# Score levels joined four blocks at a time in the second recurrent layer of a fused three-layer kernel

## What was changed

The seven levels become: the diagonal at r = 5; three block pieces at r = 6, 8 and 10 (`HG_BLOCKS`) with s = 1, 4 and 16; the halves of a 128-token tile at r = 11. Steps r = 7 and r = 9 have no piece of the younger pair.

A block piece handles groups of four blocks of s tokens: block 0's keys meet the queries of blocks 1, 2 and 3, block 1's those of 2 and 3, block 2's those of 3, each with its own decay product. `hw` holds the queries in eight slots of s tokens per group of four blocks, and slots 1 to 6 are the six variants that the piece needs, so one matmul streams 192 of 256 columns. VectorE makes the variants (`hg_variants`), then the next block size's ranked queries (one product over three slots, and ScalarE copies the fourth, `hg_move`), two products on the keys `hk`, and three predicated copies with masks `pick` of 192 columns. `low_banks` joins banks 0 and 1 for the output of four matmuls at 256-column distance. `yg` at r = 14 moves ahead of the younger pair's pieces in VectorE's list. The constants grow by 192 columns.

```diff
-C_DIST = C_PICK + len(LEVELS) * P // 2
+C_DIST = C_PICK + 3 * 192 + P // 2
...
+HG_BLOCKS = (6, 8, 10)
...
-            QK = sb("QK", [P, 2, 2, 2 * T], stack=ph)
+            hk = sb("hk", [P, 2, 2 * T], stack=ph)
+            hw = sb("hw", [P, 2, 4 * T], stack=ph)
...
-        SB = [ctx.enter_context(nc.psum_tensor(f"bank{i}", [P, 512], F32)) for i in range(4)]
+        low_banks = ctx.enter_context(nc.psum_tensor("bank01", [P, 1024], F32))
+        SB = [low_banks[:, 0:512], low_banks[:, 512:1024]]
+        SB += [ctx.enter_context(nc.psum_tensor(f"bank{i}", [P, 512], F32)) for i in (2, 3)]
...
+        def ranked(p, n):
+
+            if n == 3:
+                return q0[:, p % 2, :].rearrange("p (m b c) -> p m b c", b=2, c=64)
+            return hw[:, n % 2, :].rearrange("p (m c r) -> p m c r", c=4, r=4 ** n)[:, :, 0:2, :]
...
-            def hg_levels(p, k):
-
-                par, s = p % 2, LEVELS[k - 1]
-                if k == 1:
-                    pe.wait_ge(hg_gated, p + 1)
-                    if p > 0:
-                        pe.wait_ge(hg_cross, p)
-                        pe.wait_ge(hg_picked, 7 * p)
-                else:
-                    pe.wait_ge(hg_level, 7 * p + k - 1)
-                    pe.wait_ge(hg_picked, 7 * p + max(k - 2, 1))
+            def hg_diagonal(p):
+
+                pe.wait_ge(hg_q, p + 1)
+                if p > 0:
+                    pe.wait_ge(hg_cross, p)
+                for u in range(4):
+                    last = pe.matmul(SB[0][:, u * P:(u + 1) * P], tokens_of(hk, p % 2, u // 2, u % 2), tokens_of(q0, p % 2, u // 2, u % 2),
+                                     start=True, stop=True)
+                last.then_inc(hg_level_mm, 1)
+
+            def hg_blocks(p, n):
+
+                s = 4 ** n
+                pe.wait_ge(hg_ranked, 5 * p + n + 1)
+                pe.wait_ge(hg_picked, 5 * p + n + 1)
+                for u in range(4):
+                    six = hw[:, n % 2, u * T:(u + 1) * T].rearrange("p (m c) -> p m c", c=8 * s)[:, :, s:7 * s]
+                    last = pe.matmul(low_banks[:, u * T:u * T + 192], tokens_of(hk, p % 2, u // 2, u % 2), six, start=True, stop=True)
+                last.then_inc(hg_level_mm, 1)
+
+            def hg_halves(p):
+
+                pe.wait_ge(hg_ranked, 5 * p + 4)
+                pe.wait_ge(hg_picked, 5 * p + 4)
+                for u in range(4):
+                    last = pe.matmul(SB[0][:, u * 64:(u + 1) * 64], tokens_of(hk, p % 2, u // 2, u % 2), tokens_of(q0, p % 2, u // 2, u % 2)[:, 64:P],
+                                     start=True, stop=True)
+                last.then_inc(hg_level_mm, 1)
+
...
+
+                pe.wait_ge(hg_ranked, 5 * p + 5)
+                pe.wait_ge(hg_picked, 5 * p + 5)
...
-                pe.wait_ge(hg_picked, 7 * p + 7)
...
-                    if 5 <= r < 12:
-                        hg_levels(p, r - 4)
+                    if r == 5:
+                        hg_diagonal(p)
+                    if r in HG_BLOCKS:
+                        hg_blocks(p, HG_BLOCKS.index(r))
+                    if r == 11:
+                        hg_halves(p)
                 for p in range(HH // 2):
...
+            def hg_move(p, n):
+
+                s = 4 ** n
+                act.wait_ge(hg_ranked, 5 * p + n + 1)
+                if n > 0:
+                    act.wait_ge(hg_level_mm, 5 * p + n + 1)
+                act.activation(ranked(p, n + 1)[:, :, :, 0:s], hw[:, n % 2, :].rearrange("p (m b c) -> p m b c", b=2, c=8 * s)[:, :, :, 0:s],
+                               ACT.Copy).then_inc(hg_moved, 1)
+                settle(hg_moved)
...
+                    if r + 1 in HG_BLOCKS:
+                        hg_move(p, HG_BLOCKS.index(r + 1))
...
-            def both(par, s):
-
-                q = QK[:, par, :, :]
-                return bass.AP(q.tensor, q.offset + s, [list(q.ap[0]), [2 * T - s, 2], [2 * s, T // s], [1, s]])
-
-            def both_decays(p, s):
-
-                f = decays(p, s)
-                return bass.AP(f.tensor, f.offset, [list(f.ap[0]), [1, 2], [2, T // s], [0, s]])
+            def pairs(p, s):
+
+                link(vec.tensor_reduce(decays(p, 2 * s), decays(p, s).rearrange("p (n t) -> p n t", t=2), AX_X, ALU.mult))
+
+            def spread(f, n):
+
+                return f.unsqueeze(len(f.shape)).broadcast_to([*f.shape, n])
+
+            def hg_variants(p, n):
+
+                s = 4 ** n
+                eight = hw[:, n % 2, :].rearrange("p (n c r) -> p n c r", c=8, r=s)
+                f = decays(p, s).rearrange("p (n t) -> p n t", t=4)
+                next_two = hw[:, n % 2, :].rearrange("p (n h c r) -> p n h c r", h=2, c=4, r=s)[:, :, :, 2, :]
+                link(vec.tensor_tensor(next_two, eight[:, :, 4:6, :], spread(f[:, :, 1:3], s), ALU.mult))
+                return vec.tensor_tensor(eight[:, :, 3, :], eight[:, :, 6, :], spread(f[:, :, 1], s), ALU.mult)
 
             def hg_gate(p):
 
                 vec.wait_ge(hg_decay, 2 * p + 2)
                 vec.wait_ge(hg_q, p + 1)
+                link(vec.tensor_tensor(ranked(p, 0), q0[:, p % 2, :].rearrange("p (m b r) -> p m b r", b=2, r=1),
+                                       decays(p, 1).rearrange("p (m b r) -> p m b r", b=2, r=1), ALU.mult))
+                link(hg_variants(p, 0), hg_ranked)
+                pairs(p, 1)
+                pairs(p, 2)
+
+            def hg_diagonal(p):
+
+                vec.wait_ge(hg_level_mm, 5 * p + 1)
                 if p - 1 > 0:
-                    vec.wait_ge(hg_cross_mm, p - 1)
-                vec.tensor_tensor(QK[:, p % 2, 0, :], q0[:, p % 2, :], decays(p, 1), ALU.mult).then_inc(hg_gated, 1)
-                settle(hg_gated)
-
-            def level(p, k):
-
-                s, par = LEVELS[k - 1], p % 2
-                vec.wait_ge(hg_level_mm, 7 * p + k)
-                qk = both(par, s)
-                vec.tensor_tensor(qk, qk, both_decays(p, s), ALU.mult).then_inc(hg_level, 1)
-                settle(hg_level)
-                if k == 1:
-                    if p - 1 > 0:
-                        vec.wait_ge(hg_o, p - 1)
-                    link(vec.copy_predicated(four(AA[:, par, :]), all4(ident).bitcast(I32), four(SB[0][:, :])))
-                o = AA[:, par, :].rearrange("p (u m t r) -> p u m t r", u=4, t=2, r=s)[:, :, :, 1, :]
-                m = pick[s].rearrange("p (m r) -> p m r", r=s).unsqueeze(1).broadcast_to([P, 4, 64 // s, s])
-                vec.copy_predicated(o, m, SB[k % 2][:, 0:256].rearrange("p (u m r) -> p u m r", u=4, r=s)).then_inc(hg_picked, 1)
+                    vec.wait_ge(hg_o, p - 1)
+                vec.copy_predicated(four(AA[:, p % 2, :]), all4(ident).bitcast(I32), four(SB[0])).then_inc(hg_picked, 1)
                 settle(hg_picked)
-                if s < 64:
-                    link(vec.tensor_reduce(decays(p, 2 * s), decays(p, s).rearrange("p (n t) -> p n t", t=2), AX_X, ALU.mult))
-                if k == 1:
+
+            def hg_blocks(p, n):
+
+                s, par = 4 ** n, p % 2
+                f = decays(p, s).rearrange("p (m b t) -> p m b t", b=2, t=4)
+                three = hw[:, n % 2, :].rearrange("p (m b c) -> p m b c", b=2, c=8 * s)[:, :, :, s:4 * s]
+                if n > 0:
+                    vec.wait_ge(hg_level_mm, 5 * p + n + 1)
+                link(vec.tensor_tensor(ranked(p, n + 1)[:, :, :, s:4 * s], three, spread(f[:, :, :, 0], 3 * s), ALU.mult))
+                if n < 2:
+                    vec.wait_ge(hg_moved, 3 * p + n + 1)
+                    link(hg_variants(p, n + 1))
+                vec.wait_ge(hg_level_mm, 5 * p + n + 2)
+                keys = hk[:, par, :].rearrange("p (n t r) -> p n t r", t=2, r=s)[:, :, 0, :]
+                link(vec.tensor_tensor(keys, keys, spread(decays(p, s).rearrange("p (n t) -> p n t", t=2)[:, :, 1], s), ALU.mult))
+                keys = hk[:, par, :].rearrange("p (n t r) -> p n t r", t=2, r=2 * s)[:, :, 0, :]
+                if n == 2:
+                    vec.wait_ge(hg_moved, 3 * p + 3)
+                link(vec.tensor_tensor(keys, keys, spread(decays(p, 2 * s).rearrange("p (n t) -> p n t", t=2)[:, :, 1], 2 * s), ALU.mult), hg_ranked)
+                if n == 0:
                     free("qf", p)
+                a = AA[:, par, :].rearrange("p (u m c) -> p u m c", u=4, c=4 * s)
+                got = low_banks[:, :].rearrange("p (u c) -> p u c", u=4)[:, :, 0:192].rearrange("p u (m c) -> p u m c", c=6 * s)
+                mask = pick[s].rearrange("p (m c) -> p m c", c=6 * s).unsqueeze(1).broadcast_to([P, 4, 32 // s, 6 * s])
+                link(vec.copy_predicated(a[:, :, :, s:4 * s], mask[:, :, :, 0:3 * s], got[:, :, :, 0:3 * s]))
+                link(vec.copy_predicated(a[:, :, :, 2 * s:4 * s], mask[:, :, :, 3 * s:5 * s], got[:, :, :, 3 * s:5 * s]))
+                link(vec.copy_predicated(a[:, :, :, 3 * s:4 * s], mask[:, :, :, 5 * s:6 * s], got[:, :, :, 5 * s:6 * s]), hg_picked)
+                if n < 2:
```

(80 more changed lines are left out.)

4 lines of the change are left out of this document (1 added, 3 removed).

## The program it belongs to

```python
def hgrn2_recurrence(q, k, v, logf):
    # S_t = diag(f_t) S_{t-1} + k_t v_t^T,  o_t = S_t^T q_t
    ...
    b = jnp.cumsum(logf, axis=-2)
    ...
        decay = jnp.exp(jnp.where(incl, b_i[..., :, None, :] - b_i[..., None, :, :], -jnp.inf))
        attn = jnp.einsum("bhtd,bhsd,bhtsd->bhts", q_i, k_i, decay)
        o_i = (jnp.einsum("bhtd,bhde->bhte", q_i * jnp.exp(b_i), state)
               + jnp.einsum("bhts,bhse->bhte", attn, v_i))
```

## Baseline

| | us |
|---|---|
| median of 3 runs | 1013.06 (1012.61 to 1018.04) |
| profiled execution | 1022.64 |
| its span | 1020.9 |
| TensorE busy | 979.0 (96%) |
| VectorE busy | 427.4 (42%) |
| ScalarE busy | 502.8 (49%) |
| GpSimd busy | 670.8 (66%) |
| level matmuls (L849), 448 instructions | 58.8 |

### One profiled run, no edit

One profiled execution on the slowest core, in us unless ns is written; L12 is line 12 of the kernel. 1 busy time (PEld: TensorE's weight loads), 2 busy tenths in 40 slices (PEclk: granted clock), 3 DMA queues, 4 the chain that ended last, 5 costly groups with the idle time before them and its releaser, 6 DMA issues.

```text
span 1020.9 us, 17978 instructions
## 1 busy us (share of the span) xinstructions
PE 979.0 (96%) x7112; PEld 918.0 (90%) x7112; DVE 427.4 (42%) x752; ACT 502.8 (49%) x705; POOL 670.8 (66%) x476
## 2 busy tenths in 40 slices
PE   5999999999999999999999999999997989999996
PEld 4899999999998889999999999888886779998884
DVE  2456754386433433344444444335465262221003
ACT  3666332663235555455455554465636636654330
POOL 3984645466455888756656556669672369889981
PEclk9999999999999999999999999999997999999998
DMA  7989858769533666544444434456641046656631
GB/s 199 203 197 124 143 100 86 143 114 104 145 111 111 213 188 183 165 125 122 128 145 125 124 125 126 144 175 181 181 155 43 21 145 206 200 173 200 203 113 41
DMA packets 131099, 146.21 MB, mean 143 GB/s; under 512 B 11006, under 2 KB 95688, under 8 KB 131016
## 3 DMA queue, kind: packets, MB, share of 16 engines
q1 hardware_dynamic: 127448, 140.06, 53.7%
q10 hardware_dynamic: 3568, 5.01, 1.6%
HBM read 144.00 MB, written 1.05 MB: 142 GB/s over the span
## 4 chain that ended last, share of the span: by engine, by line
PE 83%; DVE 7%; ACT 3%; DMA 3%; POOL 3%; issue 2%; SPq 0%; DVEq 0%; ACTq 0%; POOLq 0%
PE dense L493 21%; PE dense L494 21%; PE dense L495 21%; PE bank L849 4%; DMA raw<-in_w_in_even_dram 3%; PE bank L746 2%; PE bank L749 2%; POOL wlo L470 1%; POOL wlo L469 1%; PE bank L964 1%; PE bank L764 1%; PE bank L847 1%; PE dense L562 1%; PE bank L895 1%; DVE x_lo L1510 1%
## 5 line engine op out<-in xcount | busy, mean ns | idle before, releaser
L469 POOL TENSOR_TENSOR wlo<-raw,whi 128x512 fp32r<-128x512 f32 x200 | 260.5, 1303 | 278.3 <-ACT whi L1045 275.9
L1045 ACT ACTIVATE whi<-raw 128x1024 fp32r<-128x1024 f32 x264 | 276.6, 1058 | 320.8 <-PE dense L495 284.6
L470 POOL TENSOR_TENSOR wlo<-raw,whi 128x512 fp32r<-128x512 f32 (+1 forms) x264 | 413.5, 1572 | 26.7 <-ACT whi L1045 26.5
L493 PE MATMUL dense<-x_hi,whi 128*128 128x256 f32 x1232 | 362.6, 294 | 7.7 <-DVEq L1504 3.1
L494 PE MATMUL dense<-x_lo,whi 128*128 128x256 f32 x1232 | 350.6, 285 | 0.0
L495 PE MATMUL dense<-x_hi,wlo 128*128 128x256 f32 x1232 | 350.6, 285 | 0.0
L493 PEld LDWEIGHTS dense<-x_hi,whi 128*128 128x128 f32 x1232 | 238.4, 193 | 11.9 <-issue 4.1
L494 PEld LDWEIGHTS dense<-x_lo,whi 128*128 128x128 f32 x1232 | 238.7, 194 | 1.8 <-issue 1.7
L495 PEld LDWEIGHTS dense<-x_hi,wlo 128*128 128x128 f32 x1232 | 238.0, 193 | 0.0
L493 PE MATMUL dense<-whi,ya_hi 128*128 128x512 f32 x192 | 77.7, 405 | 0.7 <-DVE ya_lo L2034 0.7
L495 PE MATMUL dense<-whi,ya_lo 128*128 128x512 f32 x192 | 75.0, 391 | 0.0
(11 more groups left out here) (294 smaller groups left out, 1422.9 us busy)
## 6 DMA issues: line engine op xcount, KB each, us to landing
raw<-in_w_in_odd_dram SPq DMA_DIRECT2D x64, 512.0 KB, 3.7
raw<-in_w_in_even_dram SPq DMA_DIRECT2D x32, 512.0 KB, 11.0
raw<-in_w_in_even_dram SPq DMA_DIRECT2D x64, 256.0 KB, 4.7
raw<-in_mlp_w_up_dram SPq DMA_DIRECT2D x32, 512.0 KB, 3.7
raw<-in_mlp_w_down_dram SPq DMA_DIRECT2D x32, 512.0 KB, 4.6
raw<-in_w_out_even_dram SPq DMA_DIRECT2D x16, 512.0 KB, 3.8
raw<-in_w_pl_gate_dram SPq DMA_DIRECT2D x16, 512.0 KB, 4.6
raw<-in_w_out_odd_dram SPq DMA_DIRECT2D x16, 512.0 KB, 3.8
```

The lines of the kernel that those rows point to most:

```text
L469: pool.tensor_tensor(wlo[:, slot, 0:half], unit_slot(u)[:, 0:half], whi[:, slot, 0:half].bitcast(F32), ALU.subtract)
L470: pool.tensor_tensor(wlo[:, slot, first:2 * half], unit_slot(u)[:, first:2 * half], whi[:, slot, first:2 * half].bitcast(F32), ALU.subtrac ...
L493: pe.matmul(out_, lh, rh, start=start, stop=False, skip_group_check=True)
L1045: act.activation(whi[:, u % NSPL, :], unit_slot(u), ACT.Copy).then_inc(hi_done, 1)
```

## Measured

New time over old: 0.9902, so faster.

| | before | after |
|---|---|---|
| median of 8 runs each, us | 1017.55 | 1006.82 |
| profiled execution, us | 1022.64 | 1008.15 |
| its span, us | 1020.9 | 1006.3 |

The ratio of the runs is 0.9902 (95% interval 0.9881 to 0.9923): 10.0 us less, between 7.8 and 12.1 (the two medians alone lie 10.7 apart). The forecast was 1004.0, within 1002 to 1010, and 9.0 us less; the time lies in the range and the sign is right. The kernel before itself has a median 4.5 us higher over eight runs than over the first three, so the forecast's own base moved, and the difference is the better test.

What follows compares the result with a forecast made beforehand. TensorE's issue was taken to bound the recurrent layer; per pair 0.84 + 0.84 + 0.89 - 1.44 = 1.13 us, eight pairs 9.0 us, off the 1013.06 median gave 1004.0 us, range 1002 to 1010.

Steps and rivals of the forecast that it cites:

- What bounds: Second recurrent layer: time is the sum of what TensorE issues, busy 33.00 of 33 us; a removed instruction gains its interval.
- Rival E: Weight supply or a later stage takes the layer's gain back, leaving 1013 us; chance 0.04.
- The sum per pair: TensorE per head pair: gains 0.84, 0.84 and 0.89 less 1.44 for wide pieces, 1.13 us; eight pairs 9.0 us.
- B: Block pieces' 192-column matmuls take 0.215 us each, nothing gained, 1013.6; if only the first block piece pays, 1007.2; chance 0.08.
- C: Block pieces' 192-column matmuls take only 0.105 us each, three pieces lose nothing, 20.6 us gained, 992.5; chance 0.02.
- the changeover: First dense matmul after a level piece takes 0.17 instead of 0.12, so a step has 0.05 us more.
- VectorE's prices: Products 0.425 us for 256 elements, 0.29 for 128; predicated copies 0.60, 0.44, 0.29, first block piece's double: 1.05, 0.75, 0.45.
- The covers: Spare time before TensorE waits for VectorE: some 3 us for r=6 to r=8, some 0.2 for r=10 to r=11.
- Rival A: Last block piece's picks cost double, TensorE waits 0.7 us per pair at r=11, gain 3.4 us, 1009.6; chance 0.12.
- The moved gated output: Older pair's gated output ahead of younger pair's r=6 in VectorE's list: ends before r=6's matmuls do, nothing charged.
- Rival D: GpSimd locks VectorE out behind r=10, up to 0.9 us per operation, 2.6 wait per pair, 1024.8 us; chance 0.04.

Runs made afterwards that it cites:

- the probe: Changed kernel with twelve extra VectorE operations (predicated copies and products) on scratch tiles in idle time ahead of the layer; 1005.54 us, one execution.

## Afterwards

### Why the prediction was right

- *What bounds.* TensorE's issue in the layer: right. The piece put back cost what it issues, 0.89; doubled picks with cover cost nothing. Rival E falls: the first attention query starts 11.9 us earlier.
- *The sum per pair*, 1.13 forecast, 1.46 measured. The block piece was 1.30 for 1.32, so the line between 128 and 512 columns held, and strided operands cost nothing (all three strides take 1.30): rivals B and C fall. Mis-sized was the changeover. It was taken as part of each step; the runs show that only 64-column pieces leave 0.05 behind them. The sum left it in place at three points where it went with the narrow piece: behind the three pieces that became wide (0.15), before the sum at r=7 (0.86 for 0.91) and before the output (0.22 for the 0.28 at 464.81 in the earlier trace rows). With 0.06 from the pieces this is the missing 0.33, but for 0.01 of rounding.
- *Where 9.0 became 10.0 to 11.7.* 11.7 to 11.9 us is the layer's part in the profiles; the runs' ratio gives 7.8 to 12.1. The predicted absolute time was 2.8 us too low: its base, the median of three runs, was low by 4.5, and the gain was forecast 1.7 smaller than the medians' difference. That the two errors cancel in part, and so the time lies as near as it does, is luck; the range of 8 us took them in.
- *VectorE's prices.* Key products 0.42 and the later picks 0.59, 0.44 and 0.30, as taken. The first block piece's picks took 0.74, 0.74 and 0.73 for 1.05, 0.75 and 0.45: the sum was right, the rule (double for short runs) was wrong, as the probe shows. The gate's variants took 0.62 and 0.40 for 0.425 and 0.29, where nobody waits.
- *The covers.* r=6 to r=8: as taken, doubled picks were free. r=10 to r=11: named as the tight one, and it is, with less in hand than thought, 0.13 for 0.2. Rival A was right about the place: 1.11 longer picks cost 1.06. It did not come because these picks copy whole 16-byte pieces.
- *The moved gated output.* It was priced at nothing, and TensorE never waits for it in the changed kernel: right. The cost of leaving it behind was named but not worked through to a time. It is 20 us, and some 5 of them come from the fall of the clock, which nothing forecast.
- *Rival D* (the lock): real, and not met by this change. Its price per product was 0.70, near the 0.9 assumed. The Trainium skill (SBUF — State Buffer, SBUF: two separate sides) has the condition of two SBUF inputs; the run with both operands in SBUF agrees, 1.12 us against 0.42.

### What to carry to other kernels

Where one engine issues without a gap, count its instructions' intervals, with the least that one takes (here 0.111 us in float32, so 64 columns cost what 128 do); joining short ones into a wide one pays where the wide one takes less than they do together. The gain stands only if each answer of the other engines still arrives: go through every wait with its own cover, since 1.1 us more on VectorE cost 1.06 at one place and 1.57 us cost nothing one step away. A reordering that gives nothing alone can be what the change rests on.

### What the runs showed of the hardware

- A predicated copy takes about 0.155 us and 4.65 ns for each 16-byte piece of its destination that it touches: 128 elements took from 0.30 to 0.75 us. The first levels' 0.75 for 256 elements in the earlier trace rows are 128 pieces each.
- A product with a stride of eight in SBUF took 0.42 for 0.29 us. The Trainium skill (SBUF — State Buffer, Door 1: The DMA port swizzle) has SBUF lines of 16 bytes, of which at least two hits are needed for full rate; these rows agree, since a stride of eight hits each line once.
- A float32 matmul instruction, of which each program matmul is two, took 0.111 us with 64 or 128 columns, 0.1625 with 192 and 0.43 with 512. Leaving out two of eight columns cost the 192-column ones nothing: the strided pieces of all three block sizes and the contiguous one put in at r=9 took 1.30 alike.
- A stall costs TensorE more than its recorded idle: 2.26 for 2.0 us in the late gated output, 1.06 for 0.82 with the doubled picks. Of this 0.16 are the overlap of matmuls, from whose modelled end idle is counted; some 0.1 comes behind the wait. After idling 2.0 us TensorE fell to the 1.2 GHz level in three of seven cases, 1.6 us more each.
